# Moving statistics and gate products between the steps of a mixing stage

**Profiler page.** How to read it: one execution, slowest core, us unless ns; L and a number is a source line. 1 busy time by engine, 2 the same in 40 slices (tenths; PEclk the granted TensorE clock), 3 DMA queues, 4 the chain that set the end, 5 groups by cost and what they waited for, 6 DMA issues and landing times. The chain is left out here.

```text
span 5591.3 us, 68589 instructions
## 1 busy us (share of the span) xinstructions
PE 5134.1 (92%) x25238; PEld 2711.6 (48%) x25272; DVE 2815.2 (50%) x4638; ACT 1830.4 (33%) x4021; POOL 2478.7 (44%) x1686
## 2 busy tenths in 40 slices
PE   6999999888888899998989999998688879999989
PEld 2454544456777433332444545444577753333334
DVE  2444534336777555551435346363467765555324
ACT  2222222223434244444012223232234333444422
POOL 1112232314444299998211322323244436899941
PEclk8999999969999799999999999999599988999999
DMA  5444533473221100000433444444632220000032
GB/s 190 135 146 139 168 125 130 145 247 131 99 85 65 54 1 9 8 7 32 177 121 124 154 142 140 142 134 135 198 126 99 89 73 1 8 1 9 5 121 106
DMA packets 411807, 561.53 MB, mean 100 GB/s; under 512 B 103096, under 2 KB 283632, under 8 KB 407120
## 3 DMA queue, kind: packets, MB, share of 16 engines
q1 hardware_dynamic: 391746, 516.72, 27.7%
q10 hardware_dynamic: 19728, 40.41, 1.9%
HBM read 402.67 MB, written 154.06 MB: 100 GB/s over the span
## 5 line engine op out<-in xcount | busy, mean ns | idle before, releaser
L2467 POOL TENSOR_TENSOR attention_PS<-attention_PS 128x1024 f32<-128x1024 f32 x548 | 1265.9, 2358 | 80.3 <-ACT attention_PS L2600 72.9
L2513 DVE TENSOR_REDUCE attention_mxp<-psum 128x1 f32<-128x512 f32 (+1 forms) x1016 | 654.2, 685 | 541.2 <-PE psum L2650 541.2
L2600 ACT ACTIVATE attention_PS<-psum 128x512 f32<-128x512 f32 (+1 forms) x1168 | 630.6, 592 | 717.1 <-PE psum L2704 695.1
L2650 PE MATMUL psum<-attention_QK 32*128 32x512 f32 (+1 forms) x2592 | 772.4, 613 | 9.1 <-DVE attention_mxp L2502 6.1
L657 POOL TENSOR_TENSOR projection_cx<-projection_cx,projection_cw 128x1152 f32<-128x1152 f32 x72 | 196.7, 2733 | 1175.2 <-DMA projection_cx<-xbc 529.7
L2698 PE MATMUL psum<-attention_QK 32*128 32x512 f32 x2336 | 664.4, 642 | 0.0
L2716 PE MATMUL psum<-attention_PS,attention_va 128*64 128x512 f32 x2336 | 627.7, 616 | 0.0
L680 PE MATMUL psum<-group_B,projection_hT 128*128 128x512 f32 (+1 forms) x1360 | 567.0, 561 | 36.1 <-ACT projection_p L819 20.0
L680 PE MATMUL psum<-group_B,projection_S 128*128 128x512 f32 (+1 forms) x1360 | 556.3, 552 | 2.3 <-DVE projection_u L994 2.3
L680 PE MATMUL psum<-projection_T,projection_S 128*128 128x512 f32 (+1 forms) x1360 | 556.1, 551 | 0.0
L680 PEld LDWEIGHTS psum<-group_B,projection_hT 128*128 128x128 f32 x1360 | 261.9, 194 | 303.1 <-issue 263.1
(11 more groups left out here) (395 smaller groups left out, 7529.7 us busy)
## 6 DMA issues: line engine op xcount, KB each, us to landing
group_B<-in_w_in SPq DMA_DIRECT2D x120, 512.0 KB, 7.6
group_B<-in_w_in SPq DMA_DIRECT2D x48, 1024.0 KB, 8.9
projection_cx<-xbc SPq DMA_DIRECT2D x216, 192.0 KB, 3.4
u<-projection_u SPq DMA_DIRECT2D x158, 256.0 KB
mixing_hg<-u SPq DMA_DIRECT2D x34, 1024.0 KB, 5.0
u<-projection_u SPq DMA_DIRECT2D x52, 512.0 KB
output_y<-y SPq DMA_DIRECT2D x34, 512.0 KB, 4.1
xc<-projection_cx SPq DMA_DIRECT2D x72, 192.0 KB, 1.9
```

The costliest lines, as they stand in the source:

```text
L2467: G.tensor_tensor(SA[x % 2][:, rs, 0:w], one[:, rs, 0:w], PT[i % PTB][:, rs, 0:w], ALU.add) \
L2513: bk.release(V.tensor_reduce(mxp[x % 2][:, q:q + nn, 2 * pr + j, a], bk[job, j][:, 0:nn * (hi - lo)].rearrange("p (q n) -> p q n", q=nn), ...
L2600: bk.release(A(PT[i % PTB][:, r, 0:w], bk["st", i, r][:, 0:w], ACT.Exp, scale=scale), ("st", i, r))
L2650: return T(out[:, at:at + hi - lo], QK[rows(r), a0, t * P:(t + 1) * P], QK[rows(r), 2 + a0, lo:hi], start=True, stop=True)
```

**Old kernel.**

| what | value |
| --- | --- |
| median of 3 runs | 5590.86 us (5589.6 to 5597.18) |
| profiled execution, its own time | 5593.15 us |
| profiled execution, its span | 5591.3 us |
| mean granted TensorE clock | 0.947 |
| TensorE busy | 5134.1 us (92%) |
| VectorE busy | 2815.2 us (50%) |
| GpSimd busy | 2478.7 us (44%) |
| ScalarE busy | 1830.4 us (33%) |

**Computes.**

```python
# mLSTM: o * hh, layernorm over each of 4 heads of 64, gate
y = head_layernorm(o * hh, norm_g.reshape(ML_HEADS, ML_DH))
y = y.reshape(*y.shape[:2], -1) * jax.nn.silu(s["ml_z"])
# SSD: skip, gate, rmsnorm over each of 2 groups of 128
y = y + d_skip[:, None] * xh
y = y.reshape(bs, t, SSM_D_INNER) * jax.nn.silu(s["ss_z"])
y = rmsnorm(y.reshape(bs, t, SSM_GROUPS, SSM_D_INNER // SSM_GROUPS), norm_g.reshape(SSM_GROUPS, -1))
# HGRN2: rmsnorm over each of 4 heads of 64, gate
o = rmsnorm(o, norm_g.reshape(HG_HEADS, HG_DV))
o = o.reshape(*o.shape[:2], -1) * jax.nn.silu(s["hg_z"])
# rmsnorm(x, g) = x * rsqrt(mean(x * x) + EPS) * g
```

**Patch.** Four things move inside the mixing's step schedule. ScalarE's squares of Y[:, 0] and Y[:, 1] (six activations with a sum) go from the statistics in step 2 to a function of their own in step 0, behind the drain of bcT; the four squares of Y[:, 2] and the making of rstd stay in step 2. VectorE's product kh goes from the end of step 1 to step 2, behind that step's Xq and Aw. GpSimd's product yo = Y * zg, 768 columns in step 4, becomes three products of 256 columns in steps 4, 5 and 6. GpSimd's making of zg goes from step 5 to step 7, and ScalarE's store of yo too. The semaphore y_ready counts three per tile, and VectorE waits for the part of Y that it is about to write. Arithmetic is the same.

```diff
--- before.py
+++ after.py
@@ -1800,11 +1800,11 @@
                         bk.wait(gp, ("A", t - 2, 0))
                     G.tensor_tensor(ksT[t % 2][:], hkT[t % 2][:, 0], hkT[t % 2][:, 1], ALU.add).then_inc(s["ks_ready"], 1)
 
-                def finish(t):
+                def finish(t, n):
                     gp.wait_ge(s["normed"], t + 1)
                     if t >= 2:
                         gp.wait_ge(s[f"y_stored{t % 2}"], 32 * (t // 2))
-                    G.tensor_tensor(yo[t % 2][:], Y[:], zg[:], ALU.mult).then_inc(s["y_ready"], 1)
+                    G.tensor_tensor(yo[t % 2][:, n], Y[:, n], zg[:, n], ALU.mult).then_inc(s["y_ready"], 1)
 
                 sum_keys(0)
                 for t in TILES:
@@ -1832,18 +1832,19 @@
                             if t:
                                 bk.freed(gp, ("CB", t - 1))
                             G.tensor_tensor(Ls[:], L[0][:], L[1][:], ALU.add).then_inc(s["Ls_ready"], 1)
-                        if v == 4 and t:
-                            finish(t - 1)
-                        if v == 5:
+                        if v in (4, 5, 6) and t:
+                            finish(t - 1, v - 4)
+                        if v == 7:
                             if t:
-                                gp.wait_ge(s["y_ready"], t)
+                                gp.wait_ge(s["y_ready"], 3 * t)
                             G.tensor_copy(zg[:, 1], gn[:, 1])
                             G.tensor_tensor(zg[:, 0], og[b][:, 1], gn[:, 0], ALU.mult)
                             hg_loaded(gp, t)
                             G.tensor_tensor(zg[:, 2], hcol(t, "hg_z"), gn[:, 2], ALU.mult).then_inc(s["zg_ready"], 1)
                             gp.wait_ge(s["zg_ready"], t + 1)
                             gp.sem_inc(s["pool_done"], 1)
-                finish(count - 1)
+                for n in range(3):
+                    finish(count - 1, n)
 
             @block.scalar
             def _(act):
@@ -1881,16 +1882,18 @@
                         act.wait_ge(s["Xk_ready"], n - 2)
                     drain(("E", t, v), f3(E[v % 2][:]), ACT.Exp)
 
-                def statistics(t):
+                def first_squares(t):
                     act.wait_ge(s["hm_ready"], t + 1)
                     act.wait_ge(s["yss_ready"], t + 1)
+                    for h in range(H):
+                        st.mark(A(sq[:, 0, h * 64:h * 64 + 64], Y[:, 0, h * 64:h * 64 + 64], ACT.Square, accum_out=ssq[:, h:h + 1]))
+                    for g in range(2):
+                        st.mark(A(sq[:, 1, g * P:g * P + P], Y[:, 1, g * P:g * P + P], ACT.Square, accum_out=ssq[:, 4 + g:5 + g]))
+
+                def statistics(t):
                     bk.freed(act, ("out", t))
                     for h in range(H):
-                        A(sq[:, 2, h * 64:h * 64 + 64], Y[:, 2, h * 64:h * 64 + 64], ACT.Square, accum_out=ssq[:, 8 + h:9 + h])
-                    for g in range(2):
-                        st.mark(A(sq[:, 1, g * P:g * P + P], Y[:, 1, g * P:g * P + P], ACT.Square, accum_out=ssq[:, 4 + g:5 + g]))
-                    for h in range(H):
-                        st.mark(A(sq[:, 0, h * 64:h * 64 + 64], Y[:, 0, h * 64:h * 64 + 64], ACT.Square, accum_out=ssq[:, h:h + 1]))
+                        st.mark(A(sq[:, 2, h * 64:h * 64 + 64], Y[:, 2, h * 64:h * 64 + 64], ACT.Square, accum_out=ssq[:, 8 + h:9 + h]))
                     st.wait()
                     A(rstd[:, 0:4], ssq[:, 0:4], ACT.Ln, scale=1.0 / 64, bias=eps[:])
                     A(rstd[:, 8:12], ssq[:, 8:12], ACT.Ln, scale=1.0 / 64, bias=eps[:])
@@ -1899,7 +1902,7 @@
                     A(rstd[:], rstd[:], ACT.Exp, scale=-0.5).then_inc(s["rstd_ready"], 1)
 
                 def store(t):
-                    act.wait_ge(s["y_ready"], t + 1)
+                    act.wait_ge(s["y_ready"], 3 * t + 3)
                     act.dma_start(k.y[t + skipped, :, 0:256], yo[t % 2][:, 0]).then_inc(s[f"y_stored{t % 2}"], 16)
                     act.dma_start(k.y[t + skipped, :, 512:1024].rearrange("p (a n) -> p a n", a=2), yo[t % 2][:, 1:3]) \
                         .then_inc(s[f"y_stored{t % 2}"], 16)
@@ -1922,6 +1925,8 @@
                             if t:
                                 bk.wait(act, ("sspast", t - 1))
                             drain(("bcT", t), f2(bcT[:]))
+                            if t:
+                                first_squares(t - 1)
                         if v == 1:
                             if t:
                                 act.wait_ge(s["kh_ready"], t)
@@ -1937,8 +1942,9 @@
                                 statistics(t - 1)
                         if v == 3:
                             drain(("ssarg1", t), f2(L[1][:]), ACT.Exp)
-                        if v == 5 and t:
+                        if v == 7 and t:
                             store(t - 1)
+                first_squares(count - 1)
                 statistics(count - 1)
                 store(count - 1)
                 for b in range(2):
@@ -1974,6 +1980,8 @@
 
                 def outputs(t):
                     bk.wait(dve, ("out", t))
+                    if t:
+                        dve.wait_ge(s["y_ready"], 3 * t)
                     ins = V.tensor_copy(Y[:, 2].rearrange("p (a x w) -> p x a w", a=2, x=2),
                                         pair(("out", t), 128).rearrange("p x (a w) -> p x a w", a=2))
                     bk.release(ins, ("out", t))
@@ -2003,10 +2011,9 @@
                                             ALU.mult).then_inc(s["Xc_ready"], 1)
                             if t:
                                 outputs(t - 1)
-                        if v == 1:
+                        if v == 2:
                             bk.freed(dve, ("sum", t))
                             V.tensor_tensor(kh[:], hcol(t, "hg_k"), eh[:], ALU.mult).then_inc(s["kh_ready"], 1)
-                        if v == 2:
                             bk.wait(dve, ("S", t))
                             for d in range(2):
                                 bk.freed(dve, (f"mlarg{d}", t))
@@ -2064,7 +2071,7 @@
                                                     .to_broadcast([P, 8, DH]), ALU.mult))
                             hm = Y[:, 0]
                             if t:
-                                dve.wait_ge(s["y_ready"], t)
+                                dve.wait_ge(s["y_ready"], 3 * t - 2)
                             st.then(V.tensor_tensor(hm.rearrange("p (a x w) -> p x a w", a=2, x=2),
                                                     num[:, 0, :, :, 0:64], num[:, 1, :, :, 0:64], ALU.add))
                             st.then(V.tensor_tensor(hm, hm, og[b][:, 0], ALU.mult))
@@ -2083,6 +2090,8 @@
                             dve.wait_ge(s["dx_ready"], t + 1)
                             st.mark(V.tensor_tensor(ysum[:, 0], ysum[:, 0], ysum[:, 1], ALU.add))
                             bk.wait(dve, ("ssown", t))
+                            if t:
+                                dve.wait_ge(s["y_ready"], 3 * t - 1)
                             ins = V.tensor_tensor(yss, bk["ssown", t][:, 0:256], dx[:], ALU.add)
                             bk.release(ins, ("ssown", t))
                             bk.freed(dve, ("ssown", t))
```

**Effect.** The kernel needs nearly the same time, 0.17% more.

The kernel became slower by a little: 5600.97 us median of 19 runs (5592.05 to 5615.4) against 5594.06 us of 19 runs of the kernel before on the same chips; ratio 1.0017, 95% interval 1.001 to 1.0023. The profiled execution took 5604.25 us, with a span of 5602.4 us.

A forecast was written before the change was run, and what follows sets the result against it. TensorE was taken as nearly always busy, except a 0.85 us wait per tile for VectorE behind ScalarE's statistics. 0.85 - 0.2 = 0.65 us times 32 tiles, about 21 us: 5591 - 21 = 5570 us, range 5554 to 5589.

The forecast's parts named there:

- its sum: Mixing stages, per tile: 0.85 us saved less 0.2 given back, 0.65 us, times 32 tiles, about 21 us.
- its 0.2 us for the zg products: Step 7, beside VectorE's yss chain, said to be on the path there: 0.2 us estimated given back per tile.
- The statistics sit on the path: Step 2: six squares (1.65 us) leave ScalarE's statistics, which end about 1.6 us sooner; TensorE's whole 0.85 us wait goes.
- The squares cost little in step 0: Step 0: ScalarE idles 1.11 us before the E; some 0.5 us delay is left, ahead of products with slack.
- kh behind VectorE's waits costs nothing: VectorE's kh moves behind its waits, so its early stall was said to cost nothing.
- strongest other side: Step 7: zg's products stretch VectorE by 1.6 us; net loss 0.75 us per tile, 24 us, 5615 us; chance of slower 0.08.
- yo's collision falls on slack: GpSimd's yo in parts: collision with VectorE shorter, partly on VectorE's slack ahead of the own-chunk products' end; no separate size.

**Why the prediction was wrong.**

The prediction was 5570 us, a gain of 0.65 us per tile; the kernel took 5601 us, 0.17% more than before. The main cause is TensorE's clock. Once per tile TensorE waits, ahead of the SSD state's increment, for VectorE's ysum product. The change lets TensorE come there sooner, and GpSimd's third part of yo holds VectorE up, so the wait grows from 1.39 to 2.05 us. Behind it the granted clock falls to 1.2 GHz in 17 tiles of 32, where it fell in 2 before; these are called slow tiles here. With useless products put into that wait, and nothing else altered, no tile was slow and the changed kernel's time went from 1.0017 to 0.9974 of that of the kernel before. That is about 24 us, and it turns a gain of some 15 us into a loss of some 9.

Two steps of the prediction made the miss: its sum put the clock at nothing, and its 0.2 us for the zg products was a quarter of what they cost.

Point by point:

- **The statistics sit on the path, and moving six squares away frees it.** Right, and undersized: 0.85 us per tile was forecast, the wait ahead of the own-chunk products. With the squares alone moved, a tile at full clock (behind one that was not slow) took 29.55 us against 30.71, 1.16 us less. Two smaller waits of TensorE went with the one forecast: for ScalarE's drain ahead of the mLSTM and HGRN2 increments, 4.3 us over 16 tiles, 0.27 us each, and nearly all of the 3.9 us over the same tiles for VectorE's Aw, 0.24 each. Against them stands 0.35 us by which the wait ahead of the SSD state's increment grew, from 1.39 to 1.74. That makes 1.0 of the 1.16 us.
- **The squares cost little in step 0, and kh behind VectorE's waits costs nothing.** The squares bore this out in the run just told: its gain of 1.16 us has their cost in step 0 in it. The kh move was not run by itself.
- **The zg products in step 7 give back 0.2 us per tile.** This term was mis-sized. With zg alone moved, a tile at full clock took 31.54 us against 30.71: 0.83 us. Two VectorE products of SSD's result were stretched, from 0.42 us to 0.85 and 0.83, and TensorE waited 0.94 us for the Aw behind them, where it had waited 0.27. The prediction saw the two engines hinder each other and named this as its strongest other side, with 1.6 us; the measured price is about half of that and four times its own estimate. In these rows the collision goes by operands: beside GpSimd's zg copy a VectorE sum with one operand in PSUM kept its 0.41 us. The Trainium skill, in "SBUF — State Buffer", section "Who interferes with whom", says that a VectorE instruction with two SBUF inputs contends with a GpSimd instruction that reads SBUF, and one with at most one SBUF input, outside the two-port modes, does not. The trace agrees in these rows.
- **In parts, yo's collision falls on slack.** Not so for the third part: it stretched a small den operation of VectorE from 0.17 us to 0.64. That made no difference to the sum: with that part put one step earlier the den operation was short again and the wait ahead of the SSD state's increment 1.57 us, but VectorE met the zg products with two products stretched in full, TensorE waited the longer for the Aw behind them, and a tile at full clock took 30.31 us for 30.33. The clock still fell, in 8 tiles. This also felled the first explanation tried after the result, which put the longer wait and all that followed down to this collision.
- **The sum leaves the clock out.** This is the step that turned the sign. At full clock the terms measured one by one, -1.16 and +0.83, make -0.33 us per tile, and the changed kernel's undisturbed tiles show -0.38 (30.33 against 30.71). Over 32 tiles that is a gain of 12 us, and the run with the wait filled shows 15. The mean tile of the changed kernel, slow ones included, is 31.22 us against 30.79: over 32 tiles a loss of some 14 us in the two profiled executions, and 9 by the ratio of all runs.

That the squares alone bring the clock down, without zg or yo, was shown: 21 slow tiles and a time of 0.998 of the kernel before's, and 0.9927 with the wait filled. A longer wait in the kernel before did it too: VectorE's ysum product made twice lengthened the wait to 2.00 us, and 14 tiles were slow.

What stays open is what makes the clock fall in one tile and not in another; the length of one wait does not settle it. Behind equal waits of 2.05 us one tile of the changed kernel was slow and the next was not. Waits of 1.57 us came with 8 slow tiles in one kernel and with 1 in another, in which TensorE still had its earlier wait of 0.86 us ahead of the own-chunk products. And behind that earlier wait, where the kernel before lost the clock in no tile, it fell in 5 tiles with zg alone moved and in 13 with the ysum product made twice, though its length was the same.

**What to carry to other kernels.**

Before a gain is added up on a busy engine, ask where the saved time goes: here part of it moved on into the next wait, which was already 1.39 us long, and behind the longer wait TensorE's clock fell. Where the granted clock of a stretch is 1.00 with waits of this kind in it, a sum by durations can miss what a shift of these waits does to the clock; filling the wait with products, even useless ones, showed in one run what the clock cost. And a GpSimd product set beside a chain of VectorE products with both operands in SBUF is to be priced at the whole stretch of each product that it meets (here about 0.4 us each, of 0.42), not at a share of it.

**What the runs showed of the hardware.**

TensorE's clock fell inside a stretch in which it was 90% busy (439.79 us of 490 in the changed kernel), behind single waits that in the rows above range from 0.86 to 2.27 us. The rows show the granted clock at 0.50 or 1.00, with means between where a stretch holds both. In the changed kernel with yo's third part one step earlier it stayed low for some 13 us, from about 1580 to 1593 us, behind one such wait, through products that left TensorE hardly idle:

```profile
1580.00:1582.00 2.00, 1.71 (x10) 1.45 (x11) 2.00 (x6) 0.60 (x1) 0.43 (x2) 0.50 0.00 0
...
1590.00:1592.00 2.00, 2.00 (x13) 1.45 (x12) 0.35 (x1) 1.74 (x11) 0.00 (x0) 0.50 0.94 352
1592.00:1594.00 2.00, 2.00 (x16) 1.83 (x15) 0.38 (x1) 1.01 (x6) 0.00 (x0) 0.67 0.99 390
1594.00:1596.00 2.00, 1.95 (x16) 1.20 (x14) 0.49 (x2) 1.20 (x3) 1.54 (x2) 1.00 1.11 357
```

The Trainium skill, in "TensorE: Matmul & The Clock Gate", section "What's actually happening", says that the slower level is the default and that activity releases the throttle, with two levels and none between. The two levels agree with these rows; that a stretch as busy as this one falls back at all was not expected.
